# Retention and latent-attention step on eight cores: where the gate weights land, the order of the middle and last stages, and the branch banks

### What is the reference?

```python
h = rms_norm(x, norm_g);  z = h @ w_in
q_r, k_r, v_r, g_r, c_q, c_kv, k_pe, g_m, mg_r, mg_m = split(z)     # mg_r, mg_m: 1024 columns each
ret_o, ret_state = retention(rope(q_r), rope(k_r), v_r)
p_ret = (head_rms(ret_o) * silu(g_r)) @ w_branch_ret
q = rms_norm(c_q) @ w_uq                                            # 8 heads, 64 + 32 wide
mla_o = latent_attention(q, rms_norm(c_kv), rope(k_pe), cache) * silu(g_m)
p_mla = mla_o @ w_branch_mla
merged = sigmoid(mg_r) * p_ret + sigmoid(mg_m) * p_mla
y = rms_norm(x + merged @ w_out)
```

### Which lines change?

Three parts. (1) The raw gate weights have slots apart from those of the split weights: two for gates 0 to 5 and two others for gates 6 to 15; the first two gates are loaded during `front`, and gate i + 2 is loaded as soon as gate i is split. The high part's copy waits for the product of gate i − 2. The second gather of latents moves from `front` to a step `lat1`, after gate 5 is split. The probability tiles and the order of the three slots of `nat` move to make room. (2) The order of `STEPS` in `middle` is new: gates 13 to 15 now stand among the value products and the last behind them, all low parts of `nat` are on VectorE, and the first `nat` copy no longer waits for all scores. (3) In `merge` the one step `mix` becomes `mul`, `mhi`, `mlo`, and the splits of both weights become separate steps for high and low; branch products go round three bank pairs, and a Sigmoid is issued in `attend` ahead of its last split.

```diff
-                load_gate(sp, T, E, 0)
+                for i in range(2):
+                    load_gate(sp, T, E, i)
...
-                    if (pk, pi) == (CU, DEC):
-                        sp.wait_ge(S["proj"], n)
-                        load_gate(sp, T, E, 1)
...
-                    for k in range(2):
-                        gather(g, T, E, k)
+                    gather(g, T, E, 0)
...
-    ON_POOL = (3, 6)
+    ON_POOL = ()
...
-             ("rbc", 0), ("gm", 7), ("gs", 8), ("turn", 0), ("gated", 0), ("ge", 7), ("turn", 1), ("ql", 0), ("gm", 8), ("gs", 9), ("new", 0), ("ge", 8), ("ups", 0)]
+             ("rbc", 0), ("ge", 6), ("turn", 0), ("gated", 0), ("ql", 0), ("gm", 7), ("gs", 8), ("turn", 1), ("ge", 7), ("new", 0), ("gm", 8), ("gs", 9), ("ge", 8), ("ups", 0)]
...
-    STEPS += [("ge", 11), ("gm", 12), ("gs", 13), ("peak", 0), ("nat", 0), ("ge", 12), ("exp", 0), ("nat", 1), ("gm", 13), ("gs", 14), ("exp", 1), ("ge", 13), ("prob", 0), ("nat", 2),
-              ("exp", 2), ("prob", 1), ("value", 0), ("gm", 14), ("gs", 15), ("nat", 3), ("exp", 3), ("ge", 14), ("value", 1), ("prob", 2), ("nat", 4), ("value", 2), ("gm", 15),
-              ("nat", 5), ("prob", 3), ("ge", 15), ("own", 0), ("value", 3), ("nat", 6), ("value", 4), ("nat", 7), ("value", 5), ("value", 6), ("last", 0), ("value", 7), ("up", 0)]
+    STEPS += [("nat", 0), ("peak", 0), ("ge", 11), ("gm", 12), ("exp", 0), ("nat", 1), ("gs", 13), ("exp", 1), ("prob", 0), ("ge", 12), ("nat", 2), ("exp", 2), ("value", 0),
+              ("prob", 1), ("nat", 3), ("exp", 3), ("value", 1), ("gm", 13), ("gs", 14), ("nat", 4), ("prob", 2), ("value", 2), ("ge", 13), ("nat", 5), ("value", 3), ("prob", 3),
+              ("gm", 14), ("gs", 15), ("own", 0), ("nat", 6), ("value", 4), ("ge", 14), ("nat", 7), ("value", 5), ("last", 0), ("value", 6), ("value", 7), ("gm", 15), ("ge", 15), ("up", 0)]
...
             for i in range(NGATES):
                 if i < NGATES - 2:
-                    sp.wait_ge(S["gate"], i + 1)
+                    sp.wait_ge(S["glo"], i + 1)
+                    if i + 2 == EARLY_GATES:
+                        sp.wait_ge(S["ro"], RH)
                     load_gate(sp, T, E, i + 2)
...
+                elif s == "lat1":
+                    g.wait_ge(S["glo"], EARLY_GATES)
+                    gather(g, T, E, 1)
...
                 elif s == "gs":
                     a.wait_ge(came[f"gate{i % 2}"], 16 * (i // 2 + 1))
-                    copy(gw[i % 2][0][:], graw[i % 2][:], "ghi")
+                    if i > 1:
+                        a.wait_ge(S["gate"], i - 1)
+                    copy(gw[i % 2][0][:], raw_gate(E, i)[:], "ghi")
...
                 elif s == "nat":
-                    a.wait_ge(S["score"], NB)
+                    a.wait_ge(S["dg"], 2)
+                    a.wait_ge(S["rbc"], 1)
+                    if i:
+                        a.wait_ge(S["score"], NB)
...
+                    if u == NPAIR - 1:
+                        a_.activation(nm[:, 0, 0:1], nm[:, 0, 0:1], ACT.Sigmoid)
...
-        STEPS = [("split", 1), ("sig", 0), ("split", 2), ("split", 3)]
+        STEPS = [("whi", 1), ("wlo", 1), ("sig", 0), ("whi", 2), ("wlo", 2), ("whi", 3), ("wlo", 3)]
         for d in range(DT):
-            STEPS += [("branch", d), ("mix", d)] + [("split", d + 4)] * (d + 4 < NL) + [("sig", d // 2 + 1)] * (d % 2 == 0 and d < DT - 2) + [("out", d, 0)]
-        STEPS += [("out", d, 1) for d in range(DT)]
+            STEPS += [("branch", d), ("mul", d)] + [("wlo", d + 3)] * (0 < d < DT - 3) + [("olo", d - 1, 0)] * (d > 0) + [("mhi", d), ("mlo", d), ("ohi", d, 0)]
+            STEPS += [("sig", d // 2 + 1)] * (d % 2 == 0 and d < DT - 2) + [("whi", d + 4)] * (d + 4 < NL)
+        STEPS += [("olo", DT - 1, 0)] + [x for d in range(DT) for x in (("ohi", d, 1), ("olo", d, 1))]
...
-                    v.tensor_tensor(mm[:, d % 2], bk[:, 2 + 2 * (d % 2):4 + 2 * (d % 2), 0:TOK], z[:, 2 * d:2 * d + 2], ALU.mult).then_inc(S["mul"], 1)
+                    v.tensor_tensor(mm[:, d % 2], bk[:, 2 * (d % 3):2 * (d % 3) + 2, 0:TOK], z[:, 2 * d:2 * d + 2], ALU.mult).then_inc(S["mul"], 1)
...
-                    if d > 1:
-                        t.wait_ge(S["mul"], d - 1)
+                    if d > 2:
+                        t.wait_ge(S["mul"], d - 2)
...
+def raw_gate(E, i):
+
+    return E["graw"][i % 2 + 2 * (i >= EARLY_GATES)]
```

More of the change, by code:

```diff
@@ L944, in middle @@
     PE_BANK = (4,) * 8 + (5, 7) * 4
-    STEPS = [("gs", 0), ("uq", 0), ("weights", 0), ("ra", 0), ("ra", 1), ("rm", 0), ("rm", 1), ("gm", 0), ("qsum", 0), ("gs", 1), ("snew", 0), ("ge", 0), ("gm", 1),
[4 rows of a table removed]
+    STEPS = [("csq", 0), ("gs", 0), ("ra", 0), ("ra", 1), ("rm", 0), ("qsum", 0), ("rm", 1), ("gm", 0), ("gs", 1), ("uq", 0), ("weights", 0), ("snew", 0), ("qbc", 0),
[4 rows of a table added]
     for b in range(NB):
@@ L995, in middle @@
         c2 = views("d_c2", (QL // P, TOK), A["handed"])
-        gw, graw, xo = E["gw"], E["graw"], E["xo"]
+        gw, xo = E["gw"], E["xo"]
         qf, qt, qd, qpf = short("d_qf", [P, 2, TOK]), E["qt"], sb("d_qd", [P, NPAIR, 2, DEC_T]), sb("d_qpf", [ROPE, NH, DEC_T])
@@ L1009, in middle @@
         den, rinv = sb("d_den", [NQ, 1]), sb("d_rinv", [P, 1])
-        pr = [sb(f"d_pr{u}", [P, G, 2, 2, NQ], F32R, A["arena"] + 16 * u * G * NQ) for u in range(2)]
+        pr = [sb("d_pr0", [P, G, 2, 2, NQ], F32R, A["s0"] + 4 * D_MODEL), E["pr1"]]
         prn, natn = sb("d_prn", [DEC_T, 2, NQ], F32R), (E["own_hi"], E["own_lo"])
         nat = [[sb(f"d_nat{u}{x}", [P, G * KL], F32R, A[at]) for x, at in enumerate(ats)]
-               for u, ats in enumerate((("qr_hi", "qr_lo"), ("kt_hi", "kt_lo"), ("squares", "masked")))]
+               for u, ats in enumerate((("squares", "masked"), ("qr_hi", "qr_lo"), ("kt_hi", "kt_lo")))]
         spare, aof = os_[:].rearrange("p h t -> p (h t)"), sb("d_aof", [P, NPAIR, DEC_T])
@@ L1144, in _ @@
                     copy(si[0][:], sraw[:], "si_h")
+                elif s == "csq":
+                    a.activation(csq, cq[:], ACT.Square).then_inc(S["csq"], 1)
                 elif s == "uq":
                     if i == 0:
-                        a.activation(csq, cq[:], ACT.Square).then_inc(S["csq"], 1)
                         a.wait_ge(uq_in, 32)
@@ L1268, in _ @@
                     v.wait_ge(S["ghi"], i + 1)
-                    v.tensor_tensor(gw[i % 2][1][:], graw[i % 2][:], gw[i % 2][0][:].bitcast(F32), ALU.subtract).then_inc(S["glo"], 1)
+                    v.tensor_tensor(gw[i % 2][1][:], raw_gate(E, i)[:], gw[i % 2][0][:].bitcast(F32), ALU.subtract).then_inc(S["glo"], 1)
                 elif s == "uq":
@@ L1420, in _ @@
                 elif s == "up":
-                    for u in range(2):
-                        v.wait_ge(zg_st[u], 16 * (NGATES // 2))
                     v.wait_ge(S["rinv"], 2)
@@ L1429, in _ @@
                     v.wait_ge(S["up"], 1)
+                    for u in range(2):
+                        v.wait_ge(zg_st[u], 16 * (NGATES // 2))
                     for e in range(2):
@@ L1939, in _ @@
                     t.matmul(bk[:, bank(s)], ones[:], dg[:].rearrange("p n q -> p (n q)"), start=True, stop=True).then_inc(S["norm"], 1)
-NGATES = 2 * D_MODEL // P
+NGATES, EARLY_GATES = 2 * D_MODEL // P, 6
 def load_gate(sp, T, E, i):
     c = NKT * (MGCOL + i % 2 * D_MODEL + i // 2 * P)
-    sp.dma_start(E["graw"][i % 2][:], T["w_in"][:, c:c + NKT * P]).then_inc(E["sem"][f"gate{i % 2}"], 16)
+    sp.dma_start(raw_gate(E, i)[:], T["w_in"][:, c:c + NKT * P]).then_inc(E["sem"][f"gate{i % 2}"], 16)
+def raw_gate(E, i):
+    return E["graw"][i % 2 + 2 * (i >= EARLY_GATES)]
 def load_branch(sp, T, to, d, arrived):
@@ L2058, in _ @@
             for s in STEPS:
-                if s[0] == "split":
+                if s[0] == "whi":
                     i = s[1]
@@ L2067, in _ @@
                     a.activation(z[:, q], z[:, q], ACT.Sigmoid).then_inc(S["sig"], 1)
-                elif s[0] == "mix":
+                elif s[0] == "mhi":
                     d = s[1]
@@ L2076, in _ @@
                     a.activation(m2[0][:, d], mm[:, d % 2, 0], ACT.Copy).then_inc(S["mhi"], 1)
-                elif s[0] == "out":
+                elif s[0] == "ohi":
                     d, e = s[1:]
@@ L2099, in _ @@
             for s in STEPS:
-                if s[0] == "split":
+                if s[0] == "wlo":
                     i = s[1]
@@ L2103, in _ @@
                     v.tensor_tensor(wt[i % 3][1][:], raw[i % RING][:], wt[i % 3][0][:].bitcast(F32), ALU.subtract).then_inc(S["wlo"], 1)
-                elif s[0] == "mix":
+                elif s[0] == "mul":
                     d = s[1]
@@ L2109, in _ @@
                         v.wait_ge(S["mlo"], d - 1)
-                    v.tensor_tensor(mm[:, d % 2], bk[:, 2 + 2 * (d % 2):4 + 2 * (d % 2), 0:TOK], z[:, 2 * d:2 * d + 2], ALU.mult).then_inc(S["mul"], 1)
```

(12 more changed lines are left out.)

### What did one profiled run look like?

One profiled execution on the slowest core, in us unless ns is written; L12 is line 12 of the kernel. 1 busy time (PEld: TensorE's weight loads), 2 busy tenths in 40 slices (PEclk: granted clock), 3 DMA queues, 4 the chain that ended last, 5 costly groups with the idle time before them and its releaser, 6 DMA issues. The chain is left out here.

```text
span 727.1 us, 10792 instructions; the slowest of 8 cores (719.5 to 727.1 us)
## 1 busy us (share of the span) xinstructions
PE 647.8 (89%) x3923; PEld 565.3 (78%) x3923; DVE 414.4 (57%) x842; ACT 310.5 (43%) x618; POOL 106.9 (15%) x153
## 2 busy tenths in 40 slices
PE   1999999999999999996799869787999999968795
PEld 1878888998899998864799747686888897858763
DVE  3555655665544532235465647454678767956744
ACT  3633333434342321113344346551577657645432
POOL 0023222221122012221122320022000000010000
PEclk9999999999999999999897979986999999998998
DMA  8762324443434301426231712339000000935001
GB/s 230 227 250 82 110 90 133 146 139 133 139 100 118 94 15 38 162 87 224 73 92 56 225 73 73 95 97 276 10 1 1 2 1 0 343 125 204 2 0 61
DMA packets 44069, 78.67 MB, mean 108 GB/s; under 512 B 7744, under 2 KB 27600, under 8 KB 43376
## 3 DMA queue, kind: packets, MB, share of 16 engines
q1 hardware_dynamic: 43296, 73.25, 32.0%
q0 software_dynamic: 720, 4.72, 2.0%
HBM read 68.08 MB, written 9.87 MB: 107 GB/s over the span
## 5 line engine op out<-in xcount | busy, mean ns | idle before, releaser
L103 PE MATMUL f_bank<-f_w,f_xt 128*128 128x512 f32 (+1 forms) x336 | 122.9, 366 | 15.8 <-DVE f_w L664 15.8
L104 PE MATMUL f_bank<-f_w,f_xt 128*128 128x512 f32 (+1 forms) x336 | 121.1, 360 | 0.0
L105 PE MATMUL f_bank<-f_w,f_xt 128*128 128x512 f32 (+1 forms) x336 | 121.0, 360 | 0.0
L103 PEld LDWEIGHTS f_bank<-f_w,f_xt 128*128 128x128 f32 x336 | 63.6, 189 | 24.7 <-issue 16.0
L105 PEld LDWEIGHTS f_bank<-f_w,f_xt 128*128 128x128 f32 x336 | 63.5, 189 | 9.3
L104 PEld LDWEIGHTS f_bank<-f_w,f_xt 128*128 128x128 f32 x336 | 63.7, 189 | 8.5
L562 ACT ACTIVATE m_kw_hi<-f_kr 128x512 fp32r<-128x512 f32 (+2 forms) x20 | 11.0, 566 | 90.0 <-POOL f_kr L465 83.3
L103 PE MATMUL d_bank<-e_xo,e_gw_hi 128*128 128x264 f32 x128 | 39.9, 311 | 8.5 <-DVE e_gw_lo L1269 7.6
L1779 ACT ACTIVATE t_prob<-t_bank,t_nm 128x512 f32<-128x512 f32 x48 | 32.9, 694 | 26.3 <-DVE t_nm L1835 26.2
L716 DVE TENSOR_TENSOR m_kw_lo<-f_kr,m_kw_hi 128x512 fp32r<-128x512 f32 (+1 forms) x16 | 11.1, 691 | 53.1 <-ACT m_kw_hi L562 53.1
L1803 DVE TENSOR_TENSOR t_pt<-t_bank,t_pt 128x512 fp32r<-128x512 f32 x48 | 33.0, 688 | 13.7 <-ACT t_pt L1759 13.2
(11 more groups left out here) (419 smaller groups left out, 1769.4 us busy)
## 6 DMA issues: line engine op xcount, KB each, us to landing
f_raw<-in_w_in SPq DMA_DIRECT2D x23, 512.0 KB, 6.3
e_gw_raw<-in_w_in SPq DMA_DIRECT2D x16, 512.0 KB, 3.6
f_x<-in_x_turned SPq DMA_DIRECT2D x14, 512.0 KB, 4.5
f_rows<-in_x_all SPq DMA_DIRECT2D x14, 512.0 KB, 5.4
between_CT<-f_ct SPq DMA_DIRECT2D x32, 128.0 KB
e_ct<-between_CT SPq DMA_DIRECT2D x8, 512.0 KB, 10.0
e_w<-in_w_branch SPq DMA_DIRECT2D x8, 512.0 KB, 6.6
e_wo<-in_w_out SPq DMA_DIRECT2D x1, 4096.0 KB, 18.6
```

The source lines that it names most:

```text
L103: pe.matmul(out, lh, rh, start=start, stop=False)
L104: pe.matmul(out, lh, rl, start=False, stop=False)
L105: return pe.matmul(out, ll, rh, start=False, stop=stop)
```

### How long did it take before?

| | |
|---|---|
| median of 3 runs | 732.57 us (731.46 to 749.38) |
| the profiled execution | 729.15 us; span of its slowest core 727.1 us |
| cores in it | 719.5 to 727.1 us, granted clock 0.949 to 0.962 |
| TensorE matmul busy | 647.8 us (89%) |
| VectorE, ScalarE, GpSimd busy | 414.4, 310.5, 106.9 us |
| HBM traffic | 107 GB/s over the span |

### What did the forecast say?

The prediction took TensorE to set the end almost everywhere, with VectorE soon bounding the last stage. It summed 732.6 − 6 (keys) − 4.5 (gates) − 3 (clock) − 4 (last stage) + 3.5 (latents) = 718.6 us, range 706 to 730.

### What happened to the run time?

Change in run time: -1.2%.

The kernel takes 723.2 us (722.04 to 724.08, 4 runs) where before it took 732.4 us: the ratio is 0.9878, 95% interval 0.9857 to 0.9898, some 9 us less. The profiled execution took 722.94 us, the span of its slowest core is 721.1 us (before 727.1), so the two profiles differ by 6 us and not by all 9. In some executions of several of these kernels a few cores had a lower granted clock and took some per cent longer; the ratios leave these executions out, and stretches are read on cores without it.

A forecast was written before the change was run, and what follows sets the result against it.

The forecast's parts named there:

- The wait for the sample row's keys: In middle, TensorE's 7.6 us wait at the keys, blamed on gate 9's late load ahead of step "new": 6 us back.
- The gate weights' low parts: Three TensorE waits for low parts of gate weights, 7.6 us; loads start about one product earlier: 4.5 us back.
- Clock, 3 us back: Shorter gaps at the keys and gates, and products moved into a low-clock window, return some clock: an estimated 3 us.
- The last stage, 4 us back: Third bank pair removes the reason for TensorE's 6.9 us bank waits, but VectorE soon bounds the stage: 4 us back.
- The late latents, 3.5 us lost: 4 MB of latents start after the last gate, some 8 us later; the prompt's first keys wait: 3.5 us given back.
- the gap they were meant for: Window with only 38 matmuls at clock 0.57, to be filled by products moved to the end; counted in the 3 us.

### Why was the prediction right in its time and wrong in its parts?

The main cause of the outcome is the order of the steps in the last stage. With the new last stage alone the kernel took 723.0 us, with the whole change 723.2 us; with the order but not the third bank pair it took 723.9 us, with the third bank pair but not the order 733.1 us, against 732.4 us before. VectorE empties the banks, and before it waited some 1.3 us in a channel block for ScalarE; in the middle of the stage its multiplies lay 4.45 to 4.81 us apart, with the third bank pair alone too, and with the new order 3.24 to 3.25 us. The rest of the change, in the middle stage, gained 4.7 us within the stage and lost 6.1 us behind it.

The forecast was 718.6 us, 706 to 730; measured were 723.2 us, inside the range, and within 2% of before, which had been called the likeliest. That is in part luck: the range is 24 us wide, and errors of both signs stand behind it. The forecast was a sum of five terms.

- *The wait for the sample row's keys, 7.6 us, comes from a gate load behind the gathers; 6 us back.* The cause was right: the load of gate 9 took 13.6 us from issue to landing (the median is 3.6 us), with the gathers beside it, and ScalarE waited 7.34 us for it right before the step that TensorE waited for. The wait fell by 5.6 us, to 2.0 (on the eight cores from 4.0 to 7.6 us to 2.0 us everywhere). But it was the order and not the earlier load: with the new slots and the old order the load took 14.3 us, ScalarE waited 6.76 us for it and TensorE 7.3 us still (3.5 to 9.2 us on the eight cores); with the whole change it took 15.1 us, and the step for the keys stood ahead of it.
- *The gate weights' low parts, 4.5 of 7.6 us back.* This came for one of the three waits and failed for the two others. The longest, 3.6 us behind the last transposed latents (3.1 to 3.6 us on the eight cores), came from weights that reached ScalarE 3.78 us late; with the new slots it is gone on all eight cores, also under the old order of steps. The two others, 4.0 us together, lay ahead of the first transposed latents. They went, and in their place TensorE waits 7.3 us (7.3 to 9.3 us on the eight cores) for ScalarE's copy of the gate before, a wait that the prediction had not seen. Gates 0 to 7 share one bank, so product i waits for copy i − 1, and the new order had that copy behind others in ScalarE's list. From the kernel after, ScalarE ahead of TensorE's 2.33 us wait that ended at 397.05 us:

```profile
395.47 0.42 ACT L1141 ACTIVATE n_qa_hi<-d_qf 128x264 fp32r<-128x264 f32 x1 [1.42 <-DVE d_qf L1339]
395.80 0.83 ACT L1141 ACTIVATE d_uq_hi<-e_uq_raw 128x768 fp32r<-128x768 f32 x1
396.53 0.37 ACT L1141 ACTIVATE d_zg<-d_bank 128x264 f32<-128x264 f32 x1
```

  The gate's result waited for a head's query and a weight split. The stretch from the first scores of retention to the first transposed latents, where these waits lie, grew from 66.2 to 72.2 us, though one gate's product fewer stands in it, and with the keys' gain behind it the two make 108.6 us before and 109.5 us after. With the new slots and the old order, and with only the last stage new, they make 109.4 and 109.5 us. That the bank's wait is the reason is read from the trace and was not tried by itself, and it is not the whole of it: the granted clock of the stretch fell as well, from 0.85 to 0.805.
- *Clock, 3 us back.* Failed in the sum: the median clock of the cores was 0.957 before and 0.956 after. No row stood behind the 3 us. The clock did come back where the old waits had been, from 0.88 to 1.00 between the first and the last transposed latents and from 0.94 to 1.00 from there to the sample row's last products, and it fell where the new ones are, from 0.85 to 0.805 ahead of the first transposed latents and from 0.84 to 0.795 at the start of the attention (medians of the eight cores).
- *The last stage, 4 us back.* The right place and sign, mis-sized: 8.6 us. The prediction took VectorE's operations (1.2 + 0.7 + 0.7 us a block and the smaller ones) as the bound that would soon stop the gain. From the third block on VectorE does run without a hole now, at 3.25 us a block until its weights are split, but it stops nothing: TensorE needs 2.9 us a block (24 products, 0.12 us apart), the banks take up the difference over the seven blocks, and TensorE waits for VectorE only 0.2 us for weights and 0.7 us near the end. What the prediction did not see is that VectorE had run at 4.45 to 4.81 us before, because of 0.6 + 0.4 + 0.3 us a block in which it waited for ScalarE. And it put the gain down to the third bank pair, which alone gave nothing (ratio 1.0015): the branches took 3.9 us less and the product behind them 4.3 us more, with 3.5 us of waiting for low parts of its weights.
- *The late latents, 3.5 us lost.* Right in kind, mis-sized: 6.1 us. The prediction counted the latents' landing alone (TensorE waited 2.9 us for it on the slowest core). The sync engine took 6.2 us to issue the eight loads, they started only after the last gate, and the stage did not end before: TensorE waited 5.5 us there in place of 2.7. With the last gate's product and copy moved ahead of the last four value products, and nothing else, the kernel took 719.3 us; with the whole old order behind the scores it took 715.8 us. Nor did the moved products fill the gap they were meant for: from the last transposed latents to the sample row's last products it was 35.8 us with them at the end and 35.4 us without.

The Trainium skill, "Perfetto Trace Analysis", section "DMA Instruction — HWDGE (DVE, Sync)", says that a transfer occupies the issuing sequencer from the end of its semaphore wait, through the wait for the lock and the making of the descriptors, and that the sequencer is free for its next instruction only after that. The trace agrees: eight loads of 512 KB, issued one behind the other, held the sync engine for 6.18 us with the whole change and 5.22 us with the last gate earlier.

Laid beside the stretches of the profiles, with the clock inside them: up to the last transposed latents the forecast had the 6 us of the keys and part of the gates' 4.5 us coming back, and 0.9 us more were needed (108.6 to 109.5). From there to the sample row's last products 5.6 us came back (41.4 to 35.8), more than the gates' term. Then 6.1 us were lost in place of 3.5, and in the last stage 8.6 us won in place of 4. In the stretch that gave 5.6 us the trace shows three changes for the better and one for the worse. The gate wait of 3.6 us is gone, by the earlier loads. A wait of 2.6 us, on all eight cores, is gone too, for which the prediction had no term: TensorE stood until GpSimd had made the low part of a latent tile, which VectorE now does (GpSimd ends at 487.33 us, TensorE goes on at 487.44):

```profile
484.99 2.34 POOL L1127 TENSOR_TENSOR d_nat<-e_lat,d_nat 128x1024 fp32r<-128x1024 f32 x1 [6.92 <-ACT d_nat L1139]
487.44 2.04 PE L1599 MATMUL d_bank<-d_nat,d_pr 128*128 128x256 f32 x8 [2.64 <-issue]
```

The clock rose from 0.94 to 1.00. Against this stands a new wait of 3.0 us for the low part of the probabilities. With the new slots and the old order of steps the stretch is 34.8 us, so its gain needs no new order. GpSimd's part and the first latent copy, which no longer waits for all scores, were not tried apart from the slots.

### What carries over to other kernels?

When one engine waits for a bank, look at the period of the engine that empties it before adding banks: if that engine has idle time inside its period, try to fill it by reordering its list first; here another bank alone only moved the wait. A wait that goes is a gain only if nothing stands right behind it in the same list, so sum stretches between marks in both kernels rather than waits. Work moved to the end of a stage to fill gaps must not hold the memory or the queue that the next stage's loads need.

### What did the runs show of the hardware?

Issuing was not free: 4.6 to 6.2 us for eight loads on one queue, and once the end of a stage waited for it. A stall cost more than its length. In the last stage before, TensorE was idle for 3.16 us, and these are products after it (idle time in brackets). From start to start it is 0.12 to 0.13 us up to the fifth, after a first step of 0.20 us, and 0.22 us for the fifteen steps behind that, an estimated 1.5 us more than at 0.12 us:

```profile
667.46 0.36 PE L103 MATMUL y_bank<-n_ro_hi,y_w_hi 128*128 128x264 f32 x1 [3.16 <-DVE y_mm L2110]
...
667.90 0.33 PE L103 MATMUL y_bank<-n_ro_hi,y_w_hi 128*128 128x264 f32 x1
668.03 0.42 PE L104 MATMUL y_bank<-n_ro_lo,y_w_hi 128*128 128x264 f32 x1
668.25 0.42 PE L105 MATMUL y_bank<-n_ro_hi,y_w_lo 128*128 128x264 f32 x1
```

The granted clock from 662 to 672 us was 0.83 there, and 1.00 in the same ten microseconds after, when that wait had gone. The Trainium skill, "TensorE: Matmul & The Clock Gate", section "What's actually happening", says that throttled is the state the array is in by default and that activity releases it, at 1.2 and 2.4 GHz; the spacing of 0.22 and 0.12 us agrees with those two levels.
